# Other orders on each engine, the convolution's last tap by ScalarE, the samples' convolution on GpSimd, and the first norm's scale loaded first

## The chip, the cores and the metric

The kernel runs on the 8 cores of one Trainium2 chip. Each core does one prompt of the batch (2048 tokens behind 16 meta tokens) and 16 of the 128 samples; the cores exchange nothing. The metric is the device time of the slowest core, in microseconds.

## What is computed

One layer of a decoder trunk. With h a token's residual row (1024 wide, after an input LayerNorm):

```python
proj = h @ w_in   # x_lru 512 | g_lru 512 | q 256 | k 256 | v 512 | g_gla 512 | a_lr 16
u, conv_new = _causal_conv(x_lru, conv_buf, conv_w, conv_b)     # y = b + sum_j full[t+j]*w[j], 4 taps
hs, lru_hT = _rg_lru(u, lru_h0, ...)      # two block-diagonal gates, h = a_t*h + x_t over time
y_lru = hs * gelu(g_lru)
log_a = log_sigmoid(a_lr @ al_w + al_b) / 16                    # GLA: 4 heads, dk 64, dv 128
o = gated linear attention(q, k, v, log_a, state)               # S_new = exp(b_last)*S + k~^T v
y_gla = o * rsqrt(mean(o*o) + eps) * gn_g * silu(g_gla)
mix = concat(y_lru, y_gla) @ w_out
h = LN(alpha*h + mix);  h = LN(alpha*h + (silu(h@wg) * (h@wu)) @ wd)
```

The samples make one such step each from states that are given (`state_conv`: the three last inputs of the convolution, `state_lru`, `state_gla`).

## The kernel before

Every engine's instruction list is written out by hand, one function per engine (`sync_prog`, `pool_prog`, `pe_prog`, `act_prog`, `dve_prog`). An instruction that others wait for raises its engine's semaphore through `up(...)` under a name such as ("ev", "q", n, hp), and `w.wait_ge(*at(...))` waits for that name. Each engine works strictly in the order of its list, so the order of the calls in the five functions is the schedule; nothing plans it.

The prompt is done in four stages, n = 0 to 3, of 512 tokens (4 tiles or chunks of 128), in the loops `for n in range(NB)` of GpSimd, TensorE, ScalarE and VectorE. p = 4(n-1) is the first tile of the stage before, t_of(n+1, j) the j-th input tile of the next one. A stage:

- narrow projection "a" and its z (L843); four x projections `xl` of 128 channels, c = 0 to 3. ScalarE copies each from its PSUM bank into XL (L1198; the three columns ahead of it come from `tails`, L1186, L1191); in stage 0 also the samples' and the meta tokens' columns (L1202, L1203). VectorE's `conv(n, c)` makes U from XL in four passes: tap 0 with the bias (L1611), taps 1 to 3 (L1619); in stage 0 also four small ones for the samples (L1615, L1624). GpSimd's `ub` casts U to UB (L636).
- q and k for two head pairs; VectorE's `qk` evicts them, times the decays of ScalarE's `exps` (L1634 to L1651).
- TensorE's `gates(n, c)` (L833, L837) on UB; `wout(p)` (L823), the out projection of a tile of the stage before, which VectorE's `mix` adds (L1549) and measures (`stats`, L1528, L1531); `fin` (L1560, L1563) ends a LayerNorm, ScalarE's `cast` (L1148) makes it bf16, TensorE's `T` transposes it (L806), ScalarE or VectorE puts it into hT (L1157, L1541). GpSimd's `rstd` (L584, L587) gives the root, and waits for the statistics.
- v by tile (L796), evicted by `vev` in turn on ScalarE (tiles 0 and 2, L1299) and VectorE (1 and 3, L1706); `kt` transposes k, VectorE's `ktev` (L1710) evicts it.
- LRU: ScalarE's `decay` (L1285), VectorE's `a2` (L1672), ScalarE's `root` (L1291, L1293), GpSimd's `xmul` (L641), VectorE's `lscan` (L1688).
- GLA by chunk g = 4n + i: `score`, `mask` (L1732), `Pm` (k times v, L885), `statev` (L1723), ScalarE's `state` (Sb, L1330) and `silu` (L1306), `o_mm` (L922, L924), `square` (L1316), VectorE's `osg` and `rsum` (L1746, L1740), GpSimd's `ytk` (L655 to L664), TensorE's `yt` (L933), VectorE's `ytev` (L1751).
- the gelu gates (`gg`), ScalarE's `gelu` (L1341), VectorE's `yl` (L1700).

The samples' GLA state goes through GpSimd: `samp_decay` (L673) and `samp_kv` (L680, L685), each on 128x1024 f32; TensorE reads it in the next stage (`samp_o`, L943).

PSUM has eight banks; five are a ring (`room`), and a matmul group that takes a bank waits until what was in it is evicted. In stages 2 and 3 units of the FFN (`fill`, gate and up products, L957) are strewn between, for the first two quarters of the tokens; GpSimd orders their weights (L620). Behind stage 3 come the rest of gate and up, and the down product with the last norm (L1134, L1940 to L1956).

SP's queue issues its loads and stores in one order, each after its own waits: `load_x` waits until the slot's last tile is cast and stored, `load_S` brings the samples' state, `load_vb` the v rows of the samples. Weights go through GpSimd's queue (`load_win`).

## Time and profile before

| what | us |
|---|---|
| median of 3 runs | 942.65 (940.81 to 1051.14) |
| the profiled execution's own time | 941.55 |
| its span, slowest core | 939.7 (others from 927.1) |
| TensorE matmul busy in it | 807.0 |
| VectorE busy | 529.8 |
| ScalarE busy | 314.1 |
| GpSimd busy | 272.6 |

Times of rows are microseconds from the span's start unless marked ns. PE is TensorE's matmuls, PEld its weight loads, DVE is VectorE, ACT ScalarE, POOL GpSimd, SP the engine whose queue orders DMAs. In a wait "A <- B" engine A sat idle until B's instruction had ended.

### The profile page before, as it was taken

Reading aid. Unit: us, or ns where it says so; the run is one execution under the profiler, and the core shown is the slowest. Engines: PE = TensorE matmul, PEld = TensorE weight load, DVE = VectorE, ACT = ScalarE, POOL = GpSimd, SP = SyncE. Lnnn points to the kernel's source line nnn. Section 1 sums busy time; section 2 is a strip of 40 time slices with the busy share of each in tenths; the row PEclk is TensorE's granted clock in tenths of the full one; section 3 lists DMA queues with packets and bytes.
Section 4 is the critical chain, followed back from the end, with each engine's and each line's share of the span. In section 5 each row is a group of like instructions: output and inputs, shape, how many; then the busy total and the mean of one; then the engine's idle time right before and its main releaser. Section 6 shows DMA issues by size and latency. Waiting matters only on the chain.

```text
span 939.7 us, 13170 instructions; the slowest of 8 cores (927.1 to 939.7 us)
## 1 busy us (share of the span) xinstructions
PE 807.0 (86%) x4360; PEld 375.7 (40%) x4360; DVE 529.8 (56%) x776; ACT 314.1 (33%) x525; POOL 272.6 (29%) x347
## 2 busy tenths in 40 slices
PE   0685777986669978999999989999999999999993
PEld 0332332532225433444444444444444444444441
DVE  6586778886694765566465546522122225656564
ACT  1357235462342632563372351221212101111111
POOL 4423543153541232411142221110110004343343
PEclk9998788887878989999999999999999999999997
DMA  7996531323454555470636672499963252232211
GB/s 203 186 209 126 137 119 40 104 77 97 127 134 102 138 115 134 125 143 17 143 90 135 131 163 67 138 201 185 182 110 68 45 179 92 92 113 93 90 66 46
DMA packets 50625, 111.84 MB, mean 119 GB/s; under 512 B 7472, under 2 KB 25600, under 8 KB 50048
## 3 DMA queue, kind: packets, MB, share of 16 engines
q0 software_dynamic: 11744, 40.60, 26.3%
q1 hardware_dynamic: 33488, 65.56, 22.1%
q10 hardware_dynamic: 5328, 4.85, 1.6%
q8 instruction: 36, 0.59, 0.2%
q14 instruction: 29, 0.24, 0.1%
HBM read 119.05 MB, written 32.61 MB: 161 GB/s over the span
## 4 chain that ended last, share of the span: by engine, by line
PE 67%; DVE 12%; issue 6%; DMA 5%; ACT 5%; POOL 2%; SPq 1%; DVEq 0%; ACTq 0%; POOLq 0%
PE ps L957 32%; PE ps L1134 17%; PE ps L823 5%; PE ps L796 5%; PE ps L791 4%; DVE s_U L1619 2%; DMA s_wgu<-wgu 2%; DMA s_hTf<-sg 1%; PE ps L806 1%; DVE s_bst L1528 1%; DMA s_b<-ln_in_b 1%; PE ps L943 1%; ACT s_hb L1148 1%; DVE s_X L1560 1%; DMA h_d<-s_Rr 1%
## 5 line engine op out<-in xcount | busy, mean ns | idle before, releaser
L957 PE MATMUL ps<-s_hT,s_wgu 128*128 128x512 bf16 (+1 forms) x1760 | 328.2, 343 | 17.0 <-DMA s_wgu<-wgu 6.8
L957 PEld LDWEIGHTS ps<-s_hT,s_wgu 128*128 128x128 bf16 x1760 | 147.5, 99 | 188.8 <-issue 32.1
L1134 PE MATMUL ps<-s_wd,s_gT 128*128 128x512 bf16 (+1 forms) x748 | 161.8, 379 | 1.4 <-DVE s_gT L1765 1.4
L1359 ACT ACTIVATE s_stmp<-ps 128x512 f32<-128x512 f32 (+1 forms) x110 | 56.5, 514 | 197.7 <-PE ps L957 141.6
L1765 DVE TENSOR_TENSOR s_gT<-s_stmp,ps 128x512 bf16<-128x512 f32 (+1 forms) x73 | 38.8, 531 | 133.8 <-PE ps L957 124.2
L791 PE MATMUL ps<-s_hT,s_win 128*128 128x512 bf16 (+3 forms) x488 | 105.6, 371 | 4.3 <-DVE s_qbd L1641 1.7
L1134 PEld LDWEIGHTS ps<-s_wd,s_gT 128*128 128x128 bf16 (+1 forms) x748 | 72.6, 97 | 90.2 <-issue 2.4
L620 POOL DMA_DIRECT2D s_wgu<-wgu x52 | 29.4, 565 | 213.2 <-PE ps L957 156.8
L1502 ACT ACTIVATE s_dres<-s_dres,s_rs 128x512 f32<-128x512 f32 (+1 forms) x34 | 25.8, 806 | 141.7 <-POOL s_rs L769 141.7
L823 PE MATMUL ps<-s_wo,s_hT 128*128 128x512 bf16 (+1 forms) x272 | 68.8, 411 | 0.2
L796 PE MATMUL ps<-s_win,s_hT 128*128 128x512 bf16 (+1 forms) x272 | 68.0, 406 | 0.0
L791 PEld LDWEIGHTS ps<-s_hT,s_win 128*128 128x128 bf16 (+1 forms) x488 | 43.2, 101 | 59.4 <-issue 20.7
L1765 DVE TENSOR_TENSOR s_gst<-s_stmp,ps 128x512 bf16<-128x512 f32 x37 | 25.4, 686 | 62.6 <-PE ps L957 46.6
L806 PE MATMUL ps<-s_identb,s_hb 128*128 128x128 bf16 (+2 forms) x272 | 23.1, 234 | 40.7 <-ACT s_hb L1148 40.7
L584 POOL TENSOR_SCALAR s_rs<-s_mv 128x1 f32<-128x1 f32 (+2 forms) x34 | 14.2, 419 | 130.7 <-DVE s_mv L1531 130.6
L1954 DVE TENSOR_TENSOR s_dres<-s_dres,s_g 128x512 f32<-128x512 f32 (+1 forms) x17 | 19.6, 1155 | 55.3 <-ACT s_dres L1502 55.3
L1619 DVE SCALAR_TENSOR_TENSOR s_U<-s_XL,s_pvec,s_U 128x512 f32<-128x512 f32 (+1 forms) x48 | 43.3, 901 | 4.1 <-DVE s_U L1619 0.5
L823 PEld LDWEIGHTS ps<-s_wo,s_hT 128*128 128x128 bf16 (+1 forms) x272 | 28.0, 105 | 36.5 <-issue 11.2
L796 PEld LDWEIGHTS ps<-s_win,s_hT 128*128 128x128 bf16 (+1 forms) x272 | 26.3, 102 | 32.5 <-issue 7.8
L636 POOL CAST s_UB<-s_U 128x512 bf16<-128x512 f32 (+1 forms) x16 | 17.9, 1127 | 73.6 <-DVE s_U L1619 28.1
L806 PEld LDWEIGHTS ps<-s_identb,s_hb 128*128 128x128 bf16 (+2 forms) x272 | 18.8, 106 | 47.8 <-issue 43.6
L1549 DVE SCALAR_TENSOR_TENSOR s_Rr<-s_Rr,ps 128x512 f32<-128x512 f32 (+1 forms) x32 | 21.6, 684 | 24.4 <-PE ps L823 19.9
(164 smaller groups left out, 996.6 us busy)
## 6 DMA issues: line engine op xcount, KB each, us to landing
s_wgu<-wgu POOLq DMA_DIRECT2D x52, 512.0 KB, 7.0
h_d<-s_Rr SPq DMA_DIRECT2D x17, 512.0 KB, 5.5
s_dres<-h_d SPq DMA_DIRECT2D x16, 512.0 KB, 3.8
y_p<-s_dres SPq DMA_DIRECT2D x32, 256.0 KB, 2.2
h_d<-s_X SPq DMA_DIRECT2D x15, 512.0 KB, 2.8
s_Rr<-h_d SPq DMA_DIRECT2D x15, 512.0 KB, 4.3
s_X<-xp SPq DMA_DIRECT2D x14, 512.0 KB, 5.0
s_wd<-wd POOLq DMA_DIRECT2D x11, 512.0 KB, 13.5
```

What stands on the lines that cost most here:

```text
L620: e.dma_start(out=wgu[:, x, :, :, :].rearrange("p g k c -> p (g k c)"), in_=wgu_in[f]).then_inc(*land("ld_f%d" % x, "wgu", l))
L791: t = e.matmul(out, lhsT=wt[:, k, m0:m0 + m], rhs=hT[:, k, cols], start=(k == 0), stop=(k == 7))
L796: t = e.matmul(out, lhsT=hT[:, k, c0:c0 + m], rhs=wt[:, k, :], start=(k == 0), stop=(k == 7))
L806: i = e.transpose(out=pb[:, 128 * k:128 * k + P], in_=src[:P, 128 * k:128 * k + 128], identity=identb[:P, :P])
L823: t = e.matmul(ps[0:P, b, :], lhsT=hT[:, k, col:col + P], rhs=wo[:, k, 512 * half:512 * half + 512], start=(k == 0), stop=(k == 7))
L957: m = e.matmul(ps[:, b, 0:N], lhsT=wgu[:, x, g, k, :], rhs=hT[:, k, c0:c0 + N], start=(k == 0), stop=(k == 7))
L1134: t = e.matmul(ps[0:P, b, :], lhsT=gT[:, f, c0:c0 + P], rhs=wd[:, f, 512 * half:512 * half + 512], start=(f == 0), stop=(f == NF - 1))
L1359: e.activation(out=stmp[:, 0:N], in_=ps[:, M.bank("gu", f, t, 0), 0:N], func=AF.Silu).then_inc(*up("act_done", "ev", "gu", f, t, 0))
L1502: e.activation(out=t[:, cs], in_=t[:, cs], func=AF.Identity, scale=rs[:P, x, 0:1], bias=rs[:P, x, 1:2]).then_inc(*up("act_done", "nm2", ix ...
L1549: e.scalar_tensor_tensor(out=s[:P, cs], in0=s[:P, cs], scalar=ALPHA, in1=ps[0:P, M.bank("wo", u, half), :], op0=ALU.mult, op1=ALU.add).the ...
L1619: e.scalar_tensor_tensor(out=Uv, in0=XL[:, x, s0 - 16 + j:s0 - 16 + j + 544 - s0], scalar=CW(c, j), in1=Uv, op0=ALU.mult, op1=ALU.add).the ...
L1765: e.tensor_tensor(out=gst[:, u % 2, :] if inner else gT[:, f, o0:o0 + N], in0=stmp[:, 0:N], in1=ps[:, M.bank("gu", f, t, 1), 0:N], op=ALU. ...
```

## The change

What it does:

- SP: g0 and b0 (the first norm's scale and bias) are loaded ahead of the second x tile, and the third to fifth x tile, and what stands behind them, are issued after b0 has landed.
- ScalarE evicts each x projection twice: into XL, and times tap 3 plus bias into U. VectorE's `conv` adds taps 0 to 2, three passes.
- The samples' convolution is done on GpSimd for all channels at once, ahead of the first `ub`.
- `ktev` and all of `vev` go to ScalarE, ahead of the decays; the evictions of vm, vs and ktm (stage 0) and the first `state` move ahead: those between the decays and the roots, this behind the second root.
- Other places: TensorE's `wout(p)` stands between gates 0 and 1, `Pm(-1)` ahead of the samples' gate product, `wout(p + 3)` ahead of `yt`, `T` of the third next tile one step later. GpSimd's `samp_decay` stands behind the stage's last `ytk`. ScalarE squares the chunk before ahead of `silu`. VectorE does the next tile's statistics behind both `qk`, and the first chunk's mask and state ahead of the last `a2` (stages 0, 1) or ahead of the scans (2, 3).

Its core:

```diff
@@ sync_prog
         load_x(0)
-        load_x(1)
         for k, t in enumerate((g0, b0)):
...
+        load_x(1)
+        w.wait_ge(*at("gb0", 1))
         for t in (2, 3, 4):
@@ load_vb, ub, igate
-                w.wait_ge(*at("us", 3))
+                w.wait_ge(*at("us"))
@@ pool_prog
+        def samp_conv_old():
+            w.wait_ge(*at("sct"))
+            w.wait_ge(*at("pvec"))
+            taps = pvec[:, 0:32].rearrange("p (c e) -> p c e", e=8)
+            e.tensor_tensor(out=sct[:, :, :, :], in0=sct[:, :, :, :], in1=taps[:, :, 0:3].unsqueeze(3).to_broadcast([128, 4, 3, NS]),
+                            op=ALU.mult).then_inc(*up("pool_done", "sc0"))
...
+        def samp_conv_new():
+            taps = pvec[:, 0:32].rearrange("p (c e) -> p c e", e=8)
+            w.wait_ge(*at("xls", 3))
+            e.tensor_tensor(out=sct[:, :, 1, :], in0=xst[:, :, :], in1=taps[:, :, 3:4].to_broadcast([128, 4, NS]),
+                            op=ALU.mult).then_inc(*up("pool_done", "sc4"))
...
+            e.tensor_tensor(out=U[:, :, 0:16], in0=sct[:, :, 1, :], in1=sct[:, :, 0, :], op=ALU.add).then_inc(
+                *up("pool_done", "us"))
@@ pool_prog, the stage
             load_at(n, "start")
+            if n == 0:
+                samp_conv_old()
+                samp_conv_new()
...
-            if n == 0:
-                samp_decay(0)
             ytk(4 * n + 1)
...
-            if n == 1:
-                samp_decay(1)
...
             ytk(4 * n + 3)
             load_at(n, "y3")
-            if n == 0:
-                samp_kv(0, 0)
-            if n == 1:
-                samp_kv(1, 0)
+            if nx and n < 2:
+                samp_decay(n)
+                samp_kv(n, 0)
@@ pe_prog
             gates(n, 0)
-            gates(n, 1)
             if n >= 1:
                 wout(p)
+            gates(n, 1)
...
                 if n == 0 and i == 0:
+                    Pm(-1)
                     b = room("sgs")
...
                 if i == 3:
+                    if n >= 1:
+                        wout(p + 3)
                     yt(4 * n + 1)
-                    if nx:
-                        T(0, t_of(n + 1, 2))
             if n >= 1:
-                wout(p + 3)
                 T(1, p + 1)
...
                 if c == 1:
+                    if nx:
+                        T(0, t_of(n + 1, 2))
                     yt(4 * n + 2)
@@ act_prog, xl
-            e.activation(out=XL[:, x, 19:531], in_=ps[:, b, :], func=AF.Copy).then_inc(*up("act_done", "ev", "xl", n, c))
+            e.activation(out=XL[:, x, 19:531], in_=ps[:, b, :], func=AF.Copy).then_inc(*up("act_done", "xlm", n, c))
+            if n == 0:
+                w.wait_ge(*at("pvec"))
+            else:
+                w.wait_ge(*at("H", n - 1, c))
+            e.activation(out=U[:, c, 32:544], in_=ps[:, b, :], func=AF.Identity, scale=CW(c, 3), bias=CB(c)).then_inc(
+                *up("act_done", "ev", "xl", n, c))
@@ act_prog, the stage
             vev(4 * n)
+            vev(4 * n + 1)
...
             vev(4 * n + 2)
+            vev(4 * n + 3)
             fill(n, "kt")
+            ktev(n)
             for c in range(4):
                 decay(n, c)
+            if n == 0:
...
             root(n, 0)
             root(n, 1)
+            if n == 0:
+                state(0)
...
             for i in range(4):
                 g = 4 * n + i
+                if i >= 1:
+                    square(g - 1)
                 silu(g)
...
             if n >= 1:
                 evA(1, p + 1)
+            if nx:
+                cast(0, t_of(n + 1, 2))
             gelu(n, 1)
@@ dve_prog, conv
-            e.tensor_scalar(out=Uv, in0=XL[:, x, s0 - 16:s0 - 16 + 544 - s0], scalar1=CW(c, 0), scalar2=CB(c), op0=ALU.mult,
-                            op1=ALU.add).then_inc(*up("dve_done", "u", n, c, 0))
-            for j in range(1, 4):
-                w.wait_ge(*at("u", n, c, j - 1))
+            for j in range(3):
+                if j:
+                    w.wait_ge(*at("u", n, c, j - 1))
                 e.scalar_tensor_tensor(out=Uv, in0=XL[:, x, s0 - 16 + j:s0 - 16 + j + 544 - s0], scalar=CW(c, j), in1=Uv,
                                        op0=ALU.mult, op1=ALU.add).then_inc(*up("dve_done", "u", n, c, j))
@@ dve_prog, the stage
             conv(n, 2)
-            if nx:
-                stats(0, t_of(n + 1, 0))
             qk(n, 0)
             conv(n, 3)
-            qk(n, 1)
             if n >= 2:
                 evV(1, p - 1)
+            qk(n, 1)
             if nx:
-                fin(0, t_of(n + 1, 0))
+                stats(0, t_of(n + 1, 0))
             fill(n, "k")
             if n >= 1:
                 mix(p)
+            if nx:
+                fin(0, t_of(n + 1, 0))
...
             if n >= 1:
                 mix(p + 1)
+            fill(n, "w1")
+            if n == 0:
+                statev(-1)
+            if n < 2:
+                mask(4 * n)
+                statev(4 * n)
             a2(n, 2)
             a2(n, 3)
-            fill(n, "w1")
+            if n >= 2:
+                fill(n, "a0")
+                mask(4 * n)
+                statev(4 * n)
             lscan(n, 0)
```

## Rows read from the trace of the kernel before

**Rows 1.** The page, chain that ended last, share of the span by engine.
```profile
PE 67%; DVE 12%; issue 6%; DMA 5%; ACT 5%; POOL 2%; SPq 1%; DVEq 0%; ACTq 0%; POOLq 0%
```

**Rows 2.** Stretches: each engine us (instructions), then granted clock, DMA share, GB/s.
```profile
34.00:135.00 101.00, 74.05 (x470) 34.27 (x470) 70.24 (x134) 48.49 (x107) 34.98 (x36) 0.81 0.71 149
135.00:249.50 114.50, 83.86 (x413) 38.80 (x414) 91.39 (x121) 49.16 (x83) 45.20 (x47) 0.82 0.34 97
249.50:400.00 150.50, 129.38 (x641) 59.82 (x641) 97.96 (x134) 64.60 (x102) 46.82 (x60) 0.89 0.52 120
400.00:605.00 205.00, 196.23 (x1012) 90.76 (x1011) 119.99 (x172) 87.50 (x129) 46.16 (x60) 0.99 0.49 110
```

**Rows 3.** What TensorE waited for in stage 0: total us, times, longest.
```profile
PE ps L933 <- POOL s_ytok L664: 5.6, 2, 4.0
PE ps L885 <- DVE s_Stmp L1718: 5.3, 1, 5.3
PE ps L1054 <- ACT s_pk L1428: 5.2, 1, 5.2
...
PE ps L837 <- DVE s_qbd L1641: 2.4, 1, 2.4
```

**Rows 4.** The same for stage 1.
```profile
PE ps L933 <- POOL s_ytok L664: 10.1, 2, 6.6
PE ps L833 <- DVE s_qT L1634: 6.6, 2, 3.4
...
PE ps L904 <- DVE s_scm L1732: 3.8, 1, 3.8
```

**Rows 5.** The same for stage 2.
```profile
PE ps L957 <- ACT s_osq L1316: 5.0, 1, 5.0
PE ps L833 <- DVE s_qT L1634: 4.8, 1, 4.8
PE ps L833 <- DVE s_hT L1541: 4.4, 1, 4.4
```

**Rows 6.** Timeline of the start: start us, us, engine, what [idle before].
```profile
11.76 1.27 DVE L1560 SCALAR_TENSOR_TENSOR s_X<-s_X,s_mv,s_g 32x1024 f32<-32x1024 f32 x1 [4.04 <-DMA s_b<-ln_in_b]
```

**Rows 7.** Stretch 2 to 12 us, columns as in rows 2.
```profile
2.00:12.00 10.00, 0.00 (x0) 0.00 (x0) 3.27 (x8) 0.00 (x0) 2.91 (x6) 1.00 0.86 238
```

**Rows 8.** VectorE groups by shape, stages 0 to 3: busy us, mean ns, idle.
```profile
L1611 DVE TENSOR_SCALAR s_U<-s_XL,s_pvec 128x512 f32<-128x512 f32 x12 | 7.6, 636 | 1.0 <-ACT s_XL L1198 0.9
...
L1706 DVE CAST s_vtok<-ps 128x512 bf16<-128x512 f32 x8 | 5.5, 690 | 8.6 <-PE ps L796 8.5
...
L1710 DVE COPY s_ktok<-ps 128x1024 bf16<-128x1024 bf16 x4 | 2.7, 684 | 1.7 <-PE ps L858 1.7
```

**Rows 9.** ScalarE group by shape, the same.
```profile
L1198 ACT ACTIVATE s_XL<-ps 128x512 f32<-128x512 f32 x16 | 9.5, 591 | 0.0
```

**Rows 10.** Timeline of VectorE in stage 1.
```profile
147.22 2.46 DVE L1619 SCALAR_TENSOR_TENSOR s_U<-s_XL,s_pvec,s_U 128x512 f32<-128x512 f32 x3
...
151.61 5.82 DVE L1619 SCALAR_TENSOR_TENSOR s_U<-s_XL,s_pvec,s_U 128x512 f32<-128x512 f32 x3
157.35 1.28 DVE L1528 BATCH_NORM_STATS2 s_bst<-s_X 128x6 f32<-128x512 f32 x2
```

**Rows 11.** Timeline of GpSimd in stage 1.
```profile
151.19 2.06 POOL L680 TENSOR_TENSOR s_vbx<-s_vbx,s_ks 128x1024 f32<-128x1024 f32 x1
153.40 2.62 POOL L685 TENSOR_TENSOR s_hTf<-s_hTf,s_vbx 128x1024 f32<-128x1024 f32 x1
...
240.29 4.25 POOL L673 TENSOR_TENSOR s_hTf<-s_hTf,s_ess 128x1024 f32<-128x1024 f32 x2 [10.08 <-DMA s_hTf<-sg]
```

**Rows 12.** Timeline of ScalarE in stage 1.
```profile
182.70 2.92 ACT L1285 ACTIVATE s_A<-s_A,s_dvec 128x512 f32<-128x512 f32 x4
```

**Rows 13.** The chain in order of time, stage 1: start us, us, what.
```profile
164.78 6.17 PE ps L823 x16
170.95 3.45 PE ps L796 x16
```

108 lines of the change are left out of this document (45 added, 63 removed).

## The prediction

> **What bounds the kernel now.** I read the page first: two thirds of the chain that ended last is TensorE [rows 1]. Then the busy time by stretch, cut where the page's timeline shows TensorE starting the narrow projection of a new stage (34, 135, 249.5 and 400 us). It shows two kernels in one. Stage 3 and all behind it (the stretch from 400 us) keep TensorE busy: 196.2 of 205.0 us. Before that it is not the bound: it idles 101.0 - 74.1 = 27.0 us in stage 0, 114.5 - 83.9 = 30.6 in stage 1, 150.5 - 129.4 = 21.1 in stage 2, 8.8 in stage 3 [rows 2]. VectorE works 91.4 of stage 1's 114.5 us, more than TensorE. So the change can win only ahead of 400 us, about 87 us of idle at the very most, and in stage 1 the floor is VectorE. Third, TensorE's waits in each stage say what ends last: the projections' evictions by VectorE ahead of the gates, the GLA state behind the LRU scans, GpSimd's ytok [rows 3 to 5].
>
> **The start.** VectorE idles 4.04 us until b0 has landed and begins the first norm at 11.76 [rows 6]. Today 128 + 512 + 512 + 512 = 1664 KB are ordered up to b0, and three more x tiles share the engines with them. Behind the change g0 and b0 stand ahead of x1, and x2 to x4 are issued after b0's landing. VectorE's order still takes x1's statistics before the first norm, so all 1664 KB are needed: at the 238 GB/s of this stretch [rows 7] 7.0 us after the first bytes at 2, 9.0; statistics 1.5 (1.28 [rows 10] and the aggregate behind it) give 10.5, 1.2 us sooner. Best case: x1 lands with b0 at 8, 3 us. Worst: x2, now issued after the landing, is late for its statistics, a loss of 1. I take -1.
>
> **The convolution.** VectorE loses the first of four passes, 16 instructions of about 0.64 us (12 of them 7.6 us in all) [rows 8], and 16 small ones of the samples; ScalarE gains an eviction of the kind of 0.59 us for each [rows 9]. Two v evictions (0.69 each) and the k transpose's copy (0.68) leave VectorE in each stage too [rows 8]: 4 x 0.64 + 2 x 0.69 + 0.68 = 4.6 us less per stage on an engine that is the floor of stage 1, some 4 us more on ScalarE, which is idle half of it (49.2 of 114.5) [rows 2]. In the first two convolutions of a stage nothing is won, as the extra ScalarE pass stands where VectorE's stood (0.59 for 0.64). In the last two, VectorE has a backlog and the passes count. The samples' convolution on GpSimd now waits for all four x tiles of stage 0, so UB's first cast is some 8 us later; TensorE asks for it only after q and k, later still, so it costs nothing. Without that cover it would be up to those 8 us, once.
>
> **Gates of each stage.** TensorE waits there for VectorE's q and k evictions, 6.6 us in stage 1 [rows 4] and 4.8 + 4.4 in stage 2 [rows 5]. The next tile's statistics (1.28 at 157.35 and a small aggregate, 1.5) [rows 10] now stand behind both evictions, not ahead of the first, and two or three passes are gone before them: the first comes 1.5 + 0.64 = 2.1 us sooner, the second 2.8. And wout(p), 6.2 us of TensorE work [rows 13], moves between the two gate pairs, over the second wait. Replaying stage 1 by these durations, the first v matmul (170.95) [rows 13] comes at 165.7: -5.3. Stage 2: 3.1 of the first wait and all 4.4 of the second, -7.5. Stage 0 has no wout to hide behind; its waits there (2.4 and some 2 us in smaller ones) [rows 3] shrink by 3, but ScalarE's cast now holds up the v evictions behind it, and 1 us is left. Bounds: none of it to all of it (0 to -16 over the stages).
>
> **State before the scans.** statev(-1), mask and statev of a stage's first chunk stand ahead of the last a2 and the scans. In stage 0 two waits of 5.2 and 5.3 us [rows 3] are tied to this, to the evictions of vm, vs and ktm (now ahead of the roots) and to Pm(-1), moved ahead of the samples' gates. Against it: ScalarE's decays stood ahead of the k transpose and ran while TensorE did v (2.92 us at 182.70 in stage 1) [rows 12]. They now stand behind ktev and start only after it, so the roots and GpSimd's xmul come 3 to 4 us later relative to the transpose. Replayed, chunk 0's osg in stage 0 is 3.5 us sooner in all (that holds the 1 of the gates), the second mask of stage 1 another 1.2 sooner than the gates made it.
>
> **The samples' decay behind all ytk.** In stages 0 and 1 GpSimd multiplies the samples' state between two ytk, 4.25 us in stage 1 (and about as long in stage 0), there after 10.08 us of idle, most of it for the state's load [rows 11]. TensorE's waits for ytok, 5.6 and 10.1 us [rows 3, 4], are these. After the change ytk goes first: -4.5 in stage 0 (the block itself), -6.5 in stage 1 (its longest wait) [rows 4]. The load of stage 1's second half of the state also moves: the cast of the third next tile stands after the first gelu now, SP waits for it in load_x(13), and load_S of hp 1 is queued behind that. The state then lands perhaps 8 us later; nobody waits for it but GpSimd, whose UB cast of stage 2 is needed 20 us later. Without that cover it would cost up to 8. The decay and kv (9 to 10 us together) now run in one block over the Y products and the next stage's convolution.
>
> What that block does to VectorE: three passes of a convolution took 2.46 us alone and 5.82 beside GpSimd's 2.06 and 2.62 [rows 10, 11], so 3.4 of 4.7 us were lost. The block lay beside two-input VectorE work before as well, so I take nothing for the move. The Trainium skill (SBUF — State Buffer, "SBUF: two separate sides") says that a GpSimd operation that reads SBUF and a VectorE one with two SBUF inputs exclude each other for the whole instruction. By that rule all of the 9 to 10 us could be lost at the stage border, where row and my sum have two thirds of it; the sum would be some 3 us smaller for each of two stages, about 923.
>
> **The sum.** -1 at the start; stage 0: -3.5 and -4.5 = -8; stage 1: -5.3, -1.2, -6.5 and +1 for what the longer block takes back = -12; stage 2: -7.5; stage 3, where TensorE is short of work only 8.8 us, -1. Together -29.5. In stages 2 and 3 the later decays are not yet counted: 3.5 us later roots in each, of which fill units hide half, rounded up to +4. Net -25.5. The profiled execution took 941.55 us (span 939.7), so 916.0; the median shown is 942.65, 1.1 above it, so 917.
>
> **The rivals.**
> *The clock comes up as well.* In stages 0, 1 and 2 the granted clock is 0.81, 0.82 and 0.89 [rows 2]; behind the stalls of the gates 16 matmuls took 6.17 us, and the next 16 of the same size 3.45 [rows 13]. A mean of 0.81 means that 38% of the time was at the lower of the two levels (1.2, not 2.4 GHz); at TensorE's busy share about 28 us of work in stage 0, 30 in stage 1, 28 in stage 2, half of which would be given back: 43 us if all of it went. A third of that gives 917 - 14 = 903. For it: the stalls that go are those ahead of slow stretches. Against: VectorE is the floor in stage 1, and a faster TensorE would only wait. The Trainium skill (TensorE: Matmul & The Clock Gate, "What's actually happening") says that low clock is the default which activity lifts; by that the dense order would have it more.
> *Given back to VectorE and GpSimd.* As TensorE's waits go, VectorE's 91.4 - 4.6 = 87 us of stage 1 and the order of its queue end last, and only half of 29.5 is kept: 941.55 - 14.75 + 4, and 1.1, is 932. For it: VectorE idles little in stage 1 (23 us). Against: the waits [rows 3, 4] name single blocks, not load.
> *ScalarE's queue becomes the path (the other side).* Ahead of a stage's roots it gets four convolution evictions (2.4), a v eviction (0.6) and ktev (1.0), and the 2.92 of decays lose their cover. The roots are then 3.5 us late, the v evictions behind the cast hold TensorE's banks for 2.2, and the tiles of the next stage, cast and transposed later, cost 3: 8.7 x 4 = 35 against 25.5 won, 952. It decides if, in all four stages, TensorE finds its bank or the next stage's hT held by ScalarE. Against: ScalarE's half idle stages.
> *The change does not do what it says.* The moved waits were all hidden twice (each followed at once by the next), and only the start and 1 us are left: 940.
>
> **How the numbers follow.** Forecast 917: 0.48 (its own range 908 to 925). Clock 903: 0.18. Given back 932: 0.24. ScalarE 952: 0.06. Nothing 940: 0.04. The range from 899 to 938 leaves out the ScalarE case, part of the last and a tail below. 2% is 18.9 us, a bound of 923.8, about what a measurement of this kernel can tell from no change. Faster by more: nearly all of the forecast, the clock case and a little of "given back", 0.70. Within: 0.26. Slower by over 2% (above 961.5): a part of the ScalarE case, 0.04.
>
> **What would show it.** The first norm before 11 us; a first v matmul of stage 1 about 9 + 5 us sooner than 170.95 (at 156 to 157) and no wait of 3 us at the gates of stages 1 and 2; no ytok wait over 3 us in stages 0 and 1; stage 1 starting at about 126 and stage 2 at 228 to 230; the same length of everything behind 605 us. The argument is wrong if stage 0 or 1 is as long as now, if ScalarE is what TensorE waits for, or if the gain lies behind stage 3.

## The result, and the profile after

The changed kernel takes 933.23 us (median of 4 runs, 931.79 to 934.25) against 942.66 for the kernel before on the same chip. The ratio is 0.9905, 95% interval [0.9883, 0.9928]: faster by 0.95%, about 9 us. (Ratios here and below leave out executions in which the cores of a die ran slower at a lower clock, such as the one of 1051 us of the kernel before.) Forecast were 25.5 us and 917. The sign and the range (899 to 938) held; the size did not, and the time is that of the rival "given back to VectorE and GpSimd" (932), whose reason will turn out to be only partly the right one.

Where the time went is read best by stage. I cut each core's trace where TensorE starts the narrow projection of a stage (the down projection at its first product) and take the mean of the eight cores of the profiled execution:

| kernel | start | stage 0 | stage 1 | stage 2 | stage 3 and gate/up | down | span |
|---|---|---|---|---|---|---|---|
| before | 34.4 | 99.2 | 112.8 | 152.4 | 358.2 | 176.0 | 933.1 |
| after | 35.2 | 89.6 | 106.2 | 159.8 | 359.0 | 176.0 | 925.8 |
| forecast of the difference | -1 | -8 | -12 | -7.5 | -1 (+4 for decays in 2, 3) | 0 | -25.5 |
| measured | +0.8 | -9.6 | -6.6 | **+7.4** | +0.8 | 0 | -7.3 |

(Stage 3 is cut 3 us sooner, at the output product that runs among its narrow projection, in every kernel alike.)

Stage 0 gave a little more than was forecast, stage 1 half of it, and stage 2 became longer: some 15 us of the miss lie in that one cell (13 if half of the +4 is counted there). Core 3, the slowest of after, by stretches (columns as in [rows 2]):

```profile
35.40:124.70 89.30, 72.50 (x470) 33.22 (x471) 61.04 (x111) 53.26 (x114) 32.12 (x39) 0.85 0.79 167
124.70:232.10 107.40, 86.16 (x412) 40.82 (x412) 86.69 (x113) 53.23 (x89) 48.81 (x46) 0.84 0.28 83
232.10:393.60 161.50, 136.69 (x671) 62.63 (x672) 100.36 (x130) 72.57 (x114) 57.61 (x65) 0.90 0.58 131
393.60:599.00 205.40, 195.71 (x996) 90.09 (x995) 112.73 (x163) 89.95 (x133) 46.02 (x57) 0.98 0.46 108
```

VectorE has 91.4 us of work in stage 1 before [rows 2] and 86.7 after: the 4.6 us counted in the forecast did leave it. Stage 2 is different. By the means of the cores over it, VectorE has 99.8 us against 99.6, with one pass of each convolution and three evictions fewer; GpSimd went from 48.4 to 58.1, TensorE's idle time from 19.5 to 24.7 and its busy time from 132.9 to 135.1. In stage 1 the idle time did fall, from 30.0 to 20.9, but TensorE's busy time rose there too, from 82.8 to 85.3. (The third stretch of [rows 2] ends 4.7 us ahead of core 5's real end of stage 2, 404.7, so its numbers are a little small.)

What TensorE waited for in stage 0 of after (total us, times, longest), against [rows 3]:

```profile
PE ps L929 <- DVE s_scm L1750: 5.3, 1, 5.3
PE ps L913 <- ACT s_pk L1460: 3.4, 1, 3.4
...
PE ps L958 <- POOL s_ytok L691: 1.5, 2, 0.8
```

In stage 1, against [rows 4]:

```profile
PE ps L958 <- POOL s_rs L585: 3.9, 1, 3.9
PE ps L816 <- DVE s_hT L1580: 3.3, 1, 3.3
PE ps L868 <- DVE s_pk L1627: 2.8, 1, 2.8
PE ps L858 <- ACT s_vtok L1331: 2.7, 1, 2.7
```

In stage 2, against [rows 5]:

```profile
PE ps L982 <- DMA s_wgu<-wgu: 12.6, 3, 5.0
PE ps L848 <- DVE s_hT L1580: 5.7, 1, 5.7
PE ps L982 <- DVE s_hT L1580: 2.6, 1, 2.6
PE ps L831 <- ACT s_U L1228: 1.7, 1, 1.7
```

The waits for ytok, 5.6 and 10.1 us before, are down to 1.5 in stage 0. In stage 1 the longest, 6.6 us, is gone; the 3.9 us of L958 are still a wait for ytok, now for the stage's first chunk, though the view names the small instruction that GpSimd did next:

```profile
200.76 1.04 POOL L691 TENSOR_TENSOR s_ytok<-s_sgt,s_rms 128x512 bf16<-128x512 f32 x1 [0.44 <-POOL s_rms L685]
...
202.05 0.58 PE L958 MATMUL ps<-s_identb,s_ytok 128*128 128x128 bf16 x4 [3.85 <-POOL s_rs L585]
```

This wait is 3.0 to 3.9 us on every core; before, the first chunk's transposes hardly waited (0.1 us as a mean). In stage 1 the waits of 6.6 us for q at the gates are down to 1.6 (L848 and L858), and 3.3 us for a tile's eviction (L1580) replace 0.9. In stage 2 the two waits of 4.8 and 4.4 us at the gates have become one of 5.7 at the output product (L848) that was meant to cover them, and TensorE now waits 12.6 us for feed-forward weights. That wait was there before as well, and it was the longest of the stage:

```profile
PE ps L957 <- DMA s_wgu<-wgu: 6.8, 3, 4.0
```

By the means of the cores, TensorE's waits in stage 2 went like this: for evictions at the gates and the output product from 9.1 to 6.0 us, for weights from 4.5 to 9.3, for one more tile's eviction late in the stage from 0.1 to 3.1, the rest from 5.4 to 6.1. TensorE's timeline at both places, v of stage 1 and wout(4) of stage 2:

```profile
156.52 3.62 PE L821 MATMUL ps<-s_win,s_hT 128*128 128x512 bf16 x16
...
261.86 6.19 PE L848 MATMUL ps<-s_wo,s_hT 128*128 128x512 bf16 x16 [5.69 <-DVE s_hT L1580]
```

v comes at 156.5 as forecast. The start, on VectorE's timeline, against [rows 6]:

```profile
11.08 1.29 DVE L1567 BATCH_NORM_STATS2 s_bst<-s_X 128x6 f32<-128x512 f32 x2 [5.59 <-DMA s_X<-xp]
...
12.65 1.27 DVE L1599 SCALAR_TENSOR_TENSOR s_X<-s_X,s_mv,s_g 32x1024 f32<-32x1024 f32 x1
```

Now x1 is what the first norm waits for, and it begins 0.9 us later than on core 5 of before, not sooner. Single cores scatter over some 3 to 5 us here; the means of the eight are 12.3 and 11.6.

The border of stages 1 and 2 (232.1) is the place to look at. GpSimd:

```profile
236.56 4.57 POOL L700 TENSOR_TENSOR s_hTf<-s_hTf,s_ess 128x1024 f32<-128x1024 f32 x2 [10.77 <-DMA s_hTf<-sg]
241.09 2.34 POOL L707 TENSOR_TENSOR s_vbx<-s_vbx,s_ks 128x1024 f32<-128x1024 f32 x1
243.58 2.62 POOL L712 TENSOR_TENSOR s_hTf<-s_hTf,s_vbx 128x1024 f32<-128x1024 f32 x1
...
255.08 1.89 POOL L707 TENSOR_TENSOR s_vbx<-s_vbx,s_ks 128x1024 f32<-128x1024 f32 x1 [2.99 <-DMA s_vbx<-vs_d]
257.11 2.60 POOL L712 TENSOR_TENSOR s_hTf<-s_hTf,s_vbx 128x1024 f32<-128x1024 f32 x1
```

and VectorE in the same time:

```profile
239.28 7.47 DVE L1654 SCALAR_TENSOR_TENSOR s_U<-s_XL,s_pvec,s_U 128x512 f32<-128x512 f32 x3
...
247.81 2.73 DVE L1654 SCALAR_TENSOR_TENSOR s_U<-s_XL,s_pvec,s_U 128x512 f32<-128x512 f32 x3
...
255.57 5.54 DVE L1654 SCALAR_TENSOR_TENSOR s_U<-s_XL,s_pvec,s_U 128x512 f32<-128x512 f32 x3
261.04 0.68 DVE L1580 COPY s_hT<-ps 128x1024 bf16<-128x1024 bf16 x1
```

The state of the second head pair is there only at 236.56, 111.8 us behind the start of stage 1 (105.1 before, by [rows 11] and core 5's start of stage 1 at 135.2). So the whole block of decay and the first half of kv, 9.5 us, runs inside stage 2, beside conv(2, 0), whose three passes take 7.47 us where conv(2, 1) takes 2.73. The second half of kv hits conv(2, 3). Behind that stands the copy at 261.04, which frees the bank of T(1, 3); 0.14 us after its end TensorE starts wout(4). I read three suspects from this: the order of evictions and norms, GpSimd's block, and the weights that GpSimd asks for behind it.

### The profile page after: what moved, and what is told of

Same layout as the page of the kernel before. It is cut to its first block, busy times and chain, and to the rows that moved or that the text cites. A ratio compares the mean times of both kernels' runs of the same rounds, so it can differ in the third digit from the quotient of the medians.

```text
span 930.9 us, 13155 instructions; the slowest of 8 cores (920.8 to 930.9 us)
## 1 busy us (share of the span) xinstructions
PE 811.7 (87%) x4360; PEld 377.4 (41%) x4360; DVE 511.3 (55%) x732; ACT 333.3 (36%) x557; POOL 286.4 (31%) x353
## 4 chain that ended last, share of the span: by engine, by line
PE 66%; DVE 9%; ACT 9%; issue 7%; DMA 6%; POOL 2%; ACTq 0%; DVEq 0%; SPq 0%; POOLq 0%
PE ps L982 30%; PE ps L1159 17%; PE ps L816 5%; PE ps L821 4%; PE ps L848 4%; DMA s_win<-w_in 2%; DMA s_wgu<-wgu 2%; DVE s_U L1654 1%; PE ps L968 1%; ACT s_A L1317 1%; DMA g_d<-s_gst 1%; ACT s_S L1323 1%; DVE s_bst L1567 1%; PE ps L831 1%; DVE s_X L1599 1%
## 5 line engine op out<-in xcount | busy, mean ns | idle before, releaser
L982 PE MATMUL ps<-s_hT,s_wgu 128*128 128x512 bf16 (+1 forms) x1760 | 327.7, 343 | 18.3 <-DMA s_wgu<-wgu 12.6
L816 PE MATMUL ps<-s_hT,s_win 128*128 128x512 bf16 (+3 forms) x488 | 110.9, 384 | 10.0 <-DVE s_hT L1580 3.3
L1396 ACT ACTIVATE s_stmp<-ps 128x512 f32<-128x512 f32 (+1 forms) x110 | 56.6, 514 | 169.6 <-PE ps L982 117.2
L1159 PEld LDWEIGHTS ps<-s_wd,s_gT 128*128 128x128 bf16 (+1 forms) x748 | 72.6, 97 | 90.3 <-issue 2.4
L1541 ACT ACTIVATE s_dres<-s_dres,s_rs 128x512 f32<-128x512 f32 (+1 forms) x34 | 25.8, 806 | 141.7 <-POOL s_rs L794 141.7
L821 PE MATMUL ps<-s_win,s_hT 128*128 128x512 bf16 (+1 forms) x272 | 70.5, 417 | 3.5 <-ACT s_sgt L1343 1.8
L848 PE MATMUL ps<-s_wo,s_hT 128*128 128x512 bf16 (+1 forms) x272 | 64.2, 390 | 7.0 <-DVE s_hT L1580 5.7
L1654 DVE SCALAR_TENSOR_TENSOR s_U<-s_XL,s_pvec,s_U 128x512 f32<-128x512 f32 (+1 forms) x48 | 49.9, 1040 | 10.6 <-ACT s_U L1235 3.7
L831 PE MATMUL ps<-s_identb,s_hb 128*128 128x128 bf16 (+2 forms) x272 | 22.2, 229 | 35.8 <-ACT s_hb L1173 32.7
L585 POOL TENSOR_SCALAR s_rs<-s_mv 128x1 f32<-128x1 f32 (+2 forms) x34 | 16.8, 494 | 116.9 <-DVE s_mv L1570 116.8
L848 PEld LDWEIGHTS ps<-s_wo,s_hT 128*128 128x128 bf16 (+1 forms) x272 | 26.6, 100 | 39.9 <-issue 11.8
L668 POOL TENSOR_TENSOR s_U<-s_U,s_S 128x512 f32<-128x512 f32 (+1 forms) x16 | 24.0, 1510 | 59.7 <-ACT s_S L1325 57.1
L788 POOL TENSOR_SCALAR s_rs<-s_mv 128x1 f32<-128x1 f32 (+1 forms) x17 | 3.7, 221 | 107.3 <-DVE s_mv L1973 107.3
```

Of the source, the lines that this page charges most:

```text
L668: e.tensor_tensor(out=U[:, c, lo(n):544], in0=U[:, c, lo(n):544], in1=S[:, c % 2, lo(n):544], op=ALU.mult).then_inc(*up("pool_done", "X", ...
L816: t = e.matmul(out, lhsT=wt[:, k, m0:m0 + m], rhs=hT[:, k, cols], start=(k == 0), stop=(k == 7))
L821: t = e.matmul(out, lhsT=hT[:, k, c0:c0 + m], rhs=wt[:, k, :], start=(k == 0), stop=(k == 7))
L831: i = e.transpose(out=pb[:, 128 * k:128 * k + P], in_=src[:P, 128 * k:128 * k + 128], identity=identb[:P, :P])
L848: t = e.matmul(ps[0:P, b, :], lhsT=hT[:, k, col:col + P], rhs=wo[:, k, 512 * half:512 * half + 512], start=(k == 0), stop=(k == 7))
L982: m = e.matmul(ps[:, b, 0:N], lhsT=wgu[:, x, g, k, :], rhs=hT[:, k, c0:c0 + N], start=(k == 0), stop=(k == 7))
```

## The experiments

Every ratio is against runs of the kernel before on the same chip; stages are means of eight cores of the profiled execution, as above. How far a single profile can be trusted shows in runs whose edit leaves a stage alone: in those stage 0 lies between 89.2 and 90.5 us and stage 1 between 106.0 and 106.9, but stage 2 is 1.8 us shorter than after's in a4, which only changes the first loads. So differences of stage 2 under 2 us say nothing by themselves. The cuts of code below show what an edit does to the order and leave out conditions that only choose the stage.

| run | ratio [95%] | start | stage 0 | stage 1 | stage 2 | span |
|---|---|---|---|---|---|---|
| after | 0.9905 [0.9883, 0.9928] | 35.2 | 89.6 | 106.2 | 159.8 | 925.8 |
| a1_evict_first | 0.9906 [0.9868, 0.9943] | 35.7 | 89.2 | 106.5 | 156.8 | 923.0 |
| a2_decay_first | 0.9882 [0.9832, 0.9931] | 35.1 | 87.2 | 104.3 | 158.7 | 920.9 |
| a3_square_last | 0.9987 [0.9967, 1.0006] | 35.0 | 93.6 | 108.7 | 160.0 | 931.5 |
| a4_start_back | 0.9907 [0.9875, 0.9938] | 34.3 | 89.8 | 106.7 | 158.0 | 924.3 |
| a5_samp_back | 1.0051 [1.0032, 1.0069] | 35.1 | 93.7 | 117.2 | 156.0 | 937.5 |
| b1_tile_evict | 0.9929 [0.9905, 0.9953] | 35.5 | 90.2 | 106.0 | 160.4 | 927.8 |
| b2_conv_back | 0.9986 [0.9967, 1.0004] | 35.0 | 91.2 | 106.8 | 162.6 | 931.7 |
| b3_four | 0.9825 [0.9782, 0.9869] | 34.0 | 87.5 | 104.5 | 157.2 | 917.5 |
| c1_wout_back | 0.9966 [0.9946, 0.9985] | 35.1 | 89.7 | 109.7 | 159.8 | 929.7 |
| c2_third_back | 0.9926 [0.9900, 0.9952] | 34.8 | 91.3 | 109.0 | 155.0 | 924.6 |
| c3_old_late | 0.9938 [0.9912, 0.9964] | 34.9 | 90.5 | 106.0 | 157.0 | 924.1 |
| c4_decay1_back | 1.0029 [1.0012, 1.0046] | 35.1 | 89.8 | 118.0 | 155.3 | 934.6 |
| d1_fin_back | 0.9890 [0.9866, 0.9914] | 35.2 | 90.9 | 101.4 | 155.9 | 919.6 |
| d2_small_block | 0.9841 [0.9823, 0.9859] | 35.0 | 90.3 | 106.9 | 150.2 | 917.6 |
| d3_five | 0.9788 [0.9762, 0.9815] | 34.2 | 87.5 | 99.4 | 152.8 | 909.0 |
| d4_five_third | 0.9765 [0.9744, 0.9786] | 34.3 | 87.4 | 100.1 | 152.2 | 908.6 |

### First group: one order undone at a time

**a1.** VectorE frees the bank of T(1, p - 1) one instruction group sooner.

```diff
             qk(n, 0)
-            conv(n, 3)
             if n >= 2:
                 evV(1, p - 1)
+            conv(n, 3)
             qk(n, 1)
```

> The changed kernel with one edit: VectorE evicts the transposed tile p-1 (stages 2 and 3) ahead of conv(n, 3), not behind it. Bank theory: wout(p), moved between the gate pairs to cover the second wait, takes the bank of that transpose, so TensorE's 5.7 us wait of stage 2 falls below 1.5; stage 2 (161.5 us from its narrow projection to the next one's in the profile, mean of the cores 159.8) becomes 4 to 5 us shorter, the whole 0.995 to 0.996 of the changed kernel (about 929 us). Rival (late decays and late weights set stage 2): the wait shrinks, the time comes back as waits for FFN weights, stage 2 changes by less than 1.5 us. Stages 0 and 1 as they are under both.

Stage 2 fell by 3.0 us, less than the 4 to 5 expected, stages 0 and 1 stayed, and the whole can't be told from after. The wait for the tile's bank is gone (0.2 us as a mean of the cores, 5.1 in after), but in its place the same output product waits for the second q eviction, which still stands behind conv(2, 3):

```profile
PE ps L848 <- DVE s_qT L1663: 4.1, 1, 4.1
```

**a2.** ScalarE's four decays go ahead of the fourth v eviction.

```diff
             vev(4 * n + 2)
+            for c in range(4):
+                decay(n, c)
             vev(4 * n + 3)
             fill(n, "kt")
             ktev(n)
-            for c in range(4):
-                decay(n, c)
```

> The changed kernel with one edit: ScalarE's four decays stand right behind the third v eviction again, ahead of the fourth one and of ktev. Late-decay theory: the decays behind the k transpose make roots and GpSimd's xmul 4 us later, and the loads of FFN weights stand behind xmul and hlast in GpSimd's queue, so here TensorE's wait for weights in stage 2 (12.6 us) falls to 7 to 9 and stage 2 is 3 to 5 us shorter; stages 0 and 1 are 1 to 3 us shorter each. Rival (square and silu order, or the gates): stage 2 moves by less than 1.5 us. In stages 0 and 1 it could also lose: v's fourth tile and the k transpose are evicted up to 3 us later.

Stages 0 and 1 fell by 2.4 and 1.9 us: the later decays cost about that there. Stage 2 fell by 1.1, which is under the scatter and well under the 3 to 5 expected; the interval of the whole overlaps after's.

**a3.** The square of o goes back behind silu and state, as before.

```diff
-                if i >= 1:
-                    square(g - 1)
                 silu(g)
 ...
                 if g < 15:
                     state(g + 1)
+                if i >= 1:
+                    square(g - 1)
```

> The changed kernel with one edit: ScalarE squares the chunk before behind silu and state again, as in the kernel before. Order theory: square waits for o of the chunk before, which TensorE does behind a fill unit that waits for weights; silu and the fill's silu stand behind it and hold banks (VectorE's waits for stmp rose from 15.5 to 47.5 us). Then stage 2 is 2 to 4 us shorter here, and stages 0 and 1 are 1 to 2 us longer, since ytok comes later. Rival (the held banks are covered by the other ring banks): stage 2 within 1 us, and the loss of stages 0 and 1 alone is left, the whole 1 to 3 us longer.

Stage 0 +4.0, stage 1 +2.5, stage 2 +0.2, the whole back to the time of before. An edit that the forecast did not price is worth 6 to 7 us. That it cost stage 2 something, as I expected, did not show.

**a4.** The first loads in the old order.

```diff
         load_x(0)
+        load_x(1)
         for k, t in enumerate((g0, b0)):
             ...
-        load_x(1)
-        w.wait_ge(*at("gb0", 1))
```

> The changed kernel with the old order of the first loads (x1 ahead of g0 and b0, no wait for their landing). Theory: stage 0 started 0.8 us later than before as a mean of the cores (35.2 against 34.4), since VectorE now waits for x1 and then for x2, x3, x4; with the old order stage 0 starts 0.5 to 1.5 us sooner and the whole is that much shorter. Rival (the forecast's: the new order wins 1 us, and the 0.8 is scatter between cores): stage 0 starts 0.5 to 1.5 us later.

The start is 0.9 us shorter, 34.3 as before (34.4). The five profiles with the old order (before, a4, b3, d3, d4) all start stage 0 at 34.0 to 34.4, those with the new one at 34.8 to 35.7. The whole shows no difference (0.9907).

**a5.** GpSimd's decays go back between the ytk of stages 0 and 1.

```diff
                 rstd(1, p + 2)
+            if n == 0:
+                samp_decay(0)
             ytk(4 * n + 1)
 ...
             load_at(n, "y2")
+            if n == 1:
+                samp_decay(1)
 ...
-            if nx and n < 2:
-                samp_decay(n)
+            if n < 2:
                 samp_kv(n, 0)
```

> The changed kernel with GpSimd's samp_decay back between two ytk (stages 0 and 1) and samp_kv where it was. Theory (the block moved, it did not go): GpSimd's busy time in stage 2 falls from 58 to 48 us as a mean of the cores, stage 1 gets 4 to 6 us longer (the ytok wait of 6.6 us back), stage 0 3 to 5 us longer, and stage 2 3 to 5 us shorter, since decay and kv no longer lie over its convolutions; the whole 4 us longer than the changed kernel. Rival (the block costs stage 2 nothing, as forecast): stage 2 moves by less than 1.5 us, the whole is 8 to 10 us longer, near the kernel before.

Stage 0 +4.1, stage 1 +11.0 (twice what I expected), stage 2 -3.8, the whole slower than before. In stage 1 the old wait is back and longer:

```profile
PE ps L961 <- POOL s_ytok L691: 12.6, 2, 12.4
```

So this move is the largest gain of the change, and part of it is paid for in stage 2.

### Second group: the late wait, the ScalarE tap, and a sum

**b1.** The eviction of the third next tile goes ahead of a feed-forward unit in the gelu phase.

```diff
-            fill(n, "gg1")
             if nx:
                 evV(0, t_of(n + 1, 2))
+            fill(n, "gg1")
             ytev(4 * n + 2)
```

> The changed kernel with one edit: VectorE evicts the transpose of the third next tile ahead of the fill unit of gg1, not behind it. TensorE waits 2.6 us for that eviction near the end of stage 2 on every core. Bank theory: this wait goes, stage 2 is 2 to 2.6 us shorter, the whole 0.997 to 0.998 of the changed kernel. Rival: the wait turns into one for weights (the last load is ordered behind ytok), stage 2 within 1 us. Stages 0 and 1 have no fill units there and stay.

Stage 2 160.4: nothing. The late wait stayed, its cause was another.

**b2.** The convolution's last tap returns to VectorE (four passes, ScalarE only copies).

```diff
-            e.activation(out=U[:, c, 32:544], in_=ps[:, b, :], func=AF.Identity, scale=CW(c, 3), bias=CB(c)).then_inc(
-                *up("act_done", "ev", "xl", n, c))
 ...
-            for j in range(3):
+            e.tensor_scalar(out=Uv, in0=XL[...], scalar1=CW(c, 0), scalar2=CB(c), op0=ALU.mult, op1=ALU.add)
+            for j in range(1, 4):
```

> The changed kernel with the convolution back on VectorE: one eviction by ScalarE, four VectorE passes, the samples' part still on GpSimd. Theory of the forecast (VectorE has a backlog, its passes count): stages 0, 1 and 2 are each 1 to 2.5 us longer, VectorE busy +2.5 us in each, ScalarE -2.5. Rival (the second eviction holds the bank and delays the next step as much as the pass did; TensorE's waits for ScalarE's U and elast of 1.7 and 1.0 us came with it): each stage within 1 us, stage 2 perhaps 1 shorter, the whole within 2 us of the changed kernel.

Stages 0, 1 and 2 are longer by 1.6, 0.6 and 2.8 us; ratio 0.9986. The tap on ScalarE is worth 5 to 8 us in all; how it divides over the stages is within the scatter, but for stage 0.

**b3.** a1, a2, a4 and b1 together.

> The changed kernel with four edits together: eviction of tile p-1 ahead of conv(n, 3), decays back behind the third v eviction, the third next tile's eviction ahead of gg1's fill, the old order of the first loads. If the parts add (-3.0 of the first in stage 2; -2.4, -1.9 and -1.1 of the second in stages 0, 1 and 2; -2.4 of the third; -0.9 of the fourth at the start) the span's mean over the cores falls from 925.8 by 11 to 12, to 914. If they share a cover, as weights that come late would be, stage 2 gets only 3 to 4 us shorter in place of 6.5, and the mean is 917 to 918.

0.9825: faster than either kernel. The span fell by 8.3 us, not by the 11 to 12 of a full sum: 2.4 of that sum were b1's, which is worth nothing, and in stage 2 a1 and a2 gave 2.6 together where they gave 4.1 one by one. In stages 0 and 1 (-2.1 and -1.7) a2's gain is kept.

### Third group: which part of the change makes stage 2 longer

**c1.** wout(p) back behind both gates.

```diff
             gates(n, 0)
+            gates(n, 1)
             if n >= 1:
                 wout(p)
-            gates(n, 1)
```

> One part undone: the output product of the first tile of the next half goes back behind both gate products, in stages 1, 2 and 3; all else as after. Theory A (the bank sets the wait in stage 2: the instruction behind gates(2,0) waits for a bank whose eviction stands behind conv(2,3) on VectorE, whichever instruction it is): stage 2 within 1.5 us of after's 159.8, the 4.3 to 6.0 us wait of the output product shows again at gates(2,1), and stage 1 within 1.5 us of 106.2. Theory B (as forecast, the output product covers a wait of the gates for the convolution): stage 1 longer by about 5 us and stage 2 by 4 to 7 us, the whole by some 10 us, ratio about 1.00. Whole by A: 933 us, ratio 0.990.

What TensorE waited for in stage 2 of this kernel:

```profile
PE ps L858 <- DVE s_hT L1580: 4.0, 1, 4.0
```

and in stage 1:

```profile
PE ps L858 <- DVE s_qT L1663: 3.8, 2, 2.6
```

Stage 2 is unchanged (159.8), and the wait now stands at the gates (L858), with the same releaser, the eviction L1580. Whatever comes there second waits for this bank. In stage 1, where no T(1, p - 1) is in flight, the move did hide a wait, and undoing it costs 3.5 us. Theory A holds for stage 2, and a smaller B for stage 1.

**c2.** Transposes, cast and eviction of the third next tile back into the last chunk step, on three engines.

```diff
                     yt(4 * n + 1)
+                    if nx:
+                        T(0, t_of(n + 1, 2))
 ...
                 if c == 1:
-                    if nx:
-                        T(0, t_of(n + 1, 2))
                     yt(4 * n + 2)
```

(and cast, evA and evV of the same tile in the same way, `ytev(g - 2)` ahead of the statistics again, and wout(p + 3) behind the loop).

> One part undone on three engines together: the transposes of the third tile of the next stage, its casts and its evictions go back from the gelu phase into the last step of the chunk loop, and the output product of p + 3 back behind the loop; all else as after. Theory A (this move costs: in stage 1 the transpose of the fourth tile waits 3.3 us for a bank, in stage 2 the feed-forward fill waits 2.6 us at 146 to 150, both for VectorE's evictions at the end of the gelu phase): these two waits go, stage 1 shorter by 2 to 3 us and stage 2 by 2 to 3 us, whole about 928 us, ratio 0.985. Theory B (the move pays, since the last chunk step of before waited 4 to 5 us for exponentials and masks there): stages 0 and 1 each longer by 2 to 4 us, stage 2 the same, whole 938 us, ratio 0.996.

Stage 0 +1.7, stage 1 +2.8, stage 2 -4.8; between the theories. The move pays ahead of the border; the late wait of 2.6 us stayed, so my reason for it was again the wrong one. Nor are the 4.8 us all its own: as stage 1 ended later, GpSimd's work in stage 2 fell from 58.1 to 54.6 us, so part of the block had run by then. In d4, where the tile goes back in stage 2 alone, 0.6 us are left.

**c3.** Old orders from stage 2 on: c1 and c2 for n >= 2, and on VectorE these (the next tile's statistics and the first mask too). Decays, squares and the evictions that went to ScalarE stay as in after.

```diff
             conv(n, 3)
-            if n >= 2:
-                evV(1, p - 1)
             qk(n, 1)
+            if n >= 2:
+                evV(1, p - 1)
 ...
-                fin(0, t_of(n + 1, 3))
             yl(n, 0)
 ...
                 evV(1, p + 1)
+                fin(0, t_of(n + 1, 3))
             yl(n, 1)
```

> Stages 2 and 3 alone get the old orders back on TensorE, ScalarE and VectorE where the two kernels differ (output product behind both gates, third next tile in the last chunk step, statistics ahead of the query scaling, first mask behind both a2 pairs); stages 0 and 1 stay as after, and so do the ScalarE tap, its evictions, and GpSimd's block at the border. Theory A (the 7.4 us that stage 2 lost come from the new orders there): stage 2 falls from 159.8 to 153 to 155 us in the mean of the cores, whole about 927 us, ratio 0.984. Theory B (they come from what isn't an order of these three: GpSimd's 9.7 us more work in stage 2, with the convolution's passes at 1040 ns beside it and the feed-forward weights asked for later): stage 2 stays at 158 to 160, and the waits for feed-forward weights stay at 10 us or more; whole within 2 us of 933.

Stage 2 157.0: neither 153 to 155 nor 158 to 160. These orders explain 2.8 of 7.4 us. The wait for the bank stayed (5.1 us on core 3), the late 2.6 us went.

**c4.** Only samp_decay(1) goes back ahead of the last ytk of stage 1.

```diff
             load_at(n, "y2")
+            if n == 1:
+                samp_decay(1)
             if n >= 1:
                 rstd(1, p + 3)
             ytk(4 * n + 3)
```

> GpSimd only, second head pair only: samp_decay(1) goes back ahead of the last ytk of stage 1; samp_decay(0) stays at the end of stage 0, and both first halves of samp_kv behind the last ytk. Theory A (the block's place at the border of stages 1 and 2 both earns in stage 1 and costs in stage 2, as the run with the whole block back showed: stage 1 +11.0, stage 2 -3.8): stage 1 longer by 7 to 11 us with the wait for ytok back at about 116 us, stage 2 shorter by 2 to 4 us, stage 0 as after; whole about 939 us, ratio 0.998. Theory B (the wait in stage 1 came from samp_decay(0) standing in stage 0 and its late load): stage 1 within 2 us of 106, stage 2 shorter by 3 us, whole about 930.

Stage 1 +11.8, stage 2 -4.5, stage 0 as after: theory A. This one placement carries nearly all of a5 on both sides. GpSimd in this kernel:

```profile
236.38 3.75 POOL L700 TENSOR_TENSOR s_hTf<-s_hTf,s_ess 128x1024 f32<-128x1024 f32 x2 [15.71 <-DMA s_hTf<-sg]
```

The state lands at nearly the same time as in after (236.56); GpSimd stands idle 15.7 us for it, and the last ytk and stage 1 with it.

### Fourth group: two causes measured by themselves

**d1.** c3 had removed the late wait, and among its orders was one that no other run had touched: the norm of the fourth next tile. On VectorE's timeline of after,

```profile
377.16 1.28 DVE L1599 SCALAR_TENSOR_TENSOR s_X<-s_X,s_mv,s_g 128x1024 f32<-128x1024 f32 x1
378.55 1.30 DVE L1602 SCALAR_TENSOR_TENSOR s_X<-s_X,s_rs,s_b 128x1024 f32<-128x1024 f32 x1
...
380.98 0.68 DVE L1580 COPY s_hT<-ps 128x1024 bf16<-128x1024 bf16 x1
```

and on TensorE's

```profile
381.80 3.61 PE L982 MATMUL ps<-s_hT,s_wgu 128*128 128x512 bf16 x16 [2.58 <-DVE s_hT L1580]
```

the two passes stand ahead of the copy that frees the bank. d1 puts them back behind it:

```diff
             rsum(4 * n + 3)
-            if nx:
-                fin(0, t_of(n + 1, 3))
             yl(n, 0)
             fill(n, "gg0")
             if n >= 1:
                 evV(1, p + 1)
+            if nx:
+                fin(0, t_of(n + 1, 3))
             yl(n, 1)
```

> VectorE only: the second half of the norm of the next stage's fourth tile (two passes, 2.6 us) goes back from ahead of the first gated product behind the eviction of the T(1, p + 1) bank, in stages 0, 1 and 2. Theory A (this order holds the bank: on core 3 of after the passes run from 377.16 to 379.85, the eviction stands behind them at 380.98, and TensorE waits 2.58 us until 381.80): the wait of 2.6 us late in stage 2 goes and stage 2 is shorter by 2 to 2.6 us; the 3.3 to 3.5 us wait at 99 to 103 us of stage 1 falls to under 1.5 and stage 1 is shorter by 1.5 to 2.5 us; stage 0 unchanged within 1; whole about 929 us, 4 us under after. Theory B (the passes fill time that VectorE has anyway and the fourth tile's cast then comes later): stages 1 and 2 within 1 us of after, the wait only moves to the fourth tile's transpose.

VectorE of d1 at the same place:

```profile
366.84 0.69 DVE L1580 COPY s_hT<-ps 128x1024 bf16<-128x1024 bf16 x1
367.44 1.28 DVE L1599 SCALAR_TENSOR_TENSOR s_X<-s_X,s_mv,s_g 128x1024 f32<-128x1024 f32 x1
```

and TensorE:

```profile
368.44 1.89 PE L982 MATMUL ps<-s_hT,s_wgu 128*128 128x512 bf16 x8 [0.87 <-DMA s_wgu<-wgu]
```

The bank is free before TensorE asks; what is left is 0.9 us for weights. Stage 2 fell by 3.9 us and stage 1 by 4.8, twice what I expected there (stage 0 rose by 1.3). Ratio 0.9890 [0.9866, 0.9914], overlapping after's; the mean span is 6.2 us shorter. In stage 1 the same copy (L1580) freed the bank 3.3 us late, and the product behind it then ran slowly; after and d1:

```profile
225.02 5.30 PE L816 MATMUL ps<-s_hT,s_win 128*128 128x512 bf16 x16 [3.30 <-DVE s_hT L1580]
...
218.85 3.61 PE L816 MATMUL ps<-s_hT,s_win 128*128 128x512 bf16 x16 [0.93 <-DVE s_hT L1580]
```

**d2.** GpSimd's block for the second head pair on 16 of 128 columns; the kernel leaves out the other 112 columns of these heads' sample states.

```diff
-                e.tensor_tensor(out=Sx(half), in0=Sx(half),
-                                in1=ess[...].unsqueeze(2).to_broadcast([128, 8, 128]),
+                m = 128 if hp == 0 else 16
+                e.tensor_tensor(out=Sx(half)[:, :, 0:m], in0=Sx(half)[:, :, 0:m],
+                                in1=ess[...].unsqueeze(2).to_broadcast([128, 8, m]),
```

> After, but for the second head pair GpSimd's block of the sample states (the decay and both halves of kv) works on 16 of 128 columns: the final sample states and sample outputs of these two heads are then left unfinished, all waits, loads and stores stay. It takes some 10 us of GpSimd's time out of the border of stages 1 and 2. Theory A (this block, placed at the border, is what makes stage 2 long, by running beside the convolution and by holding the norms and casts behind it in GpSimd's queue): the conv passes in stage 2 fall from 1040 to some 950 ns, the 4.3 to 6.0 us wait of the output product to 2.6 us, the waits at 0 and 16 us go, stage 2 falls from 159.8 to 153 to 155.5 us; stages 0 and 1 within 1 us; whole about 928 us. Theory B (stage 2 is long by the three engines' orders and by the feed-forward weights behind xmul and hlast): stage 2 falls by less than 2 us.

VectorE at the border in d2:

```profile
236.56 2.62 DVE L1656 SCALAR_TENSOR_TENSOR s_U<-s_XL,s_pvec,s_U 128x512 f32<-128x512 f32 x3
...
249.25 2.45 DVE L1656 SCALAR_TENSOR_TENSOR s_U<-s_XL,s_pvec,s_U 128x512 f32<-128x512 f32 x3
251.62 0.68 DVE L1582 COPY s_hT<-ps 128x1024 bf16<-128x1024 bf16 x1
```

and TensorE's waits in stage 2:

```profile
PE ps L984 <- DMA s_wgu<-wgu: 10.7, 3, 5.4
PE ps L984 <- DVE s_hT L1582: 2.6, 1, 2.6
PE ps L850 <- DVE s_hT L1582: 2.4, 1, 2.4
```

conv(2, 0) takes 2.62 us, not 7.47, conv(2, 3) 2.45, not 5.54, and the wait of wout(4) is 2.4, not 5.7. Stage 2 fell by 9.6 us to 150.2, more than the 4.3 to 6.8 expected, and 2.2 under before's; stages 0 and 1 moved under 1. Theory A: the block makes stage 2 long. Two ways lead from the block to stage 2, though, and d2 takes both away. One is VectorE, slowed beside it. The other is GpSimd's own queue, in which the loads of feed-forward weights stand behind the block and behind the UB casts, so they are ordered sooner as well; the third of them in after and in d2:

```profile
273.33 0.65 POOL L647 DMA_DIRECT2D s_wgu<-wgu  x1
...
261.34 0.65 POOL L647 DMA_DIRECT2D s_wgu<-wgu  x1
```

That is 41.2 and 30.4 us behind the stage's start (40.1 and 30.6 as means of the cores; 40.2 before). TensorE still waits for weights 10.7 us, so the block is not why it waits for them at all; but which part of the 9.6 us came through earlier weights is not told apart. Of the 9.6, 6.1 are idle time and 3.4 busy time of TensorE.

**d3.** a1, a2, a4 and d1 in one kernel.

> Four small orders together on after: VectorE's eviction of T(1, p - 1) ahead of conv(n, 3); the four decays ahead of the fourth v eviction; the norm of the fourth next tile back behind the T(1, p + 1) eviction; the old order of the first loads. Theory A (their gains add up, since each frees another wait): stage 0 by 2.5 us, stage 1 by 4 us, stage 2 by 5 to 6 us, start by 1 us under after's, whole 920 to 923 us, ratio 0.979. Theory B (the bound after is one that all of them share, GpSimd's block and the weights behind it): no better than b3_four's 0.9825, since what one frees the next wait takes.

Stage 0 -2.1, stage 1 -6.8, stage 2 -7.0, start -1.0; 918.81 us (median of 4), ratio 0.9788. Theory A: a2 and d1 gave 6.7 in stage 1 one by one, a1, a2 and d1 8.0 in stage 2.

**d4.** d3, and in stage 2 alone the third tile as in c2.

> As d3_five, and in stage 2 alone the third next tile's transposes, cast and eviction back in the last chunk step. Theory A (in stage 2 that step waits for weights anyway, so the transposes cost nothing there and TensorE's busy time falls by 1 to 2 us, as in c3_old_late): stage 2 another 1 to 2 us shorter than d3_five. Theory B: no difference, within 1 us.

Stage 2 another 0.6 us shorter: no difference to d3, theory B. It has the lowest median of all, 916.67 us (914.18 to 918.24), ratio 0.9765 [0.9744, 0.9786], which overlaps d3's. By stretches, core 3:

```profile
33.55:120.62 87.07, 70.21 (x471) 32.80 (x471) 61.74 (x111) 53.08 (x114) 32.79 (x40) 0.88 0.82 170
120.62:219.65 99.03, 80.06 (x414) 39.72 (x413) 85.51 (x113) 52.77 (x89) 46.10 (x45) 0.90 0.29 86
219.65:376.50 156.85, 133.96 (x671) 62.52 (x671) 100.59 (x130) 74.88 (x116) 58.62 (x65) 0.91 0.60 136
```

What TensorE still waits for in its stage 2:

```profile
PE ps L981 <- DMA s_wgu<-wgu: 12.6, 4, 5.5
PE ps L847 <- DVE s_qT L1670: 4.5, 1, 4.5
```

GpSimd's block (GpSimd has 58.6 us of work in stage 2 here, 57.6 in after) and the weights are untouched by it; d2 is the measure of what the first could give.

## Why the prediction was right and wrong

**The start (-1, measured +0.8).** The bound on the other side held, with another late transfer than the one I named: not x2 but x1, ordered behind g0 and b0, lands last, at 11 us and not at 9. The 1664 KB were priced at the 238 GB/s of the old order; in the new one the stretch from 2 to 12 us moved 206 GB/s. Undone (a4), 0.9 us come back.

**Convolution (no term of its own).** "In the last two VectorE has a backlog and the passes count": right in kind. Undone (b2), 5 to 8 us.

**Stage 0 (-8, measured -9.6).** The waits named did shrink: ytok 5.6 to 1.5, the state's 5.3 away, pk 5.2 to 3.4, with 5.3 for the first mask new. The block behind all ytk is worth 4.1 (a5), forecast 4.5. But 4.0 us are the square ahead of silu (a3), which the forecast never mentions. So the sum is good partly by luck: a term that I left out, against a later decay (2.4, a2).

**Stage 1 (-12, measured -6.6).** The gates gave 3.5 by c1 for the output product alone (forecast 5.3 with the evictions; v comes 31.8 us after the stage's start against 35.8). The block is worth more than its 6.5: put back, 11 to 12. Against it, the first chunk's ytok came 2.7 us later in the stage (75.9 against 73.2, means of the cores), though v came 3.8 sooner: GpSimd's xmul, behind the later decays and roots, ends 4.3 later. That is the new wait of 3.9 us, where I had written "no ytok wait over 3 us". Missing was a cost: the norm of the fourth next tile ahead of a bank's eviction, 4.8 us by d1. Neither the list of changes nor the cuts of the diff ahead of the prediction name this move, and I did not ask which bank stood behind those two passes. With it undone stage 1 is 11.4 us shorter than before, close to the forecast, but not by the forecast's sum alone: TensorE's idle time had fallen by 9.1 us already in after, and 3.9 of d1's 4.8 are busy time.

**Stage 2 (-7.5, measured +7.4): the step that failed.** It is the sentence "3.1 of the first wait and all 4.4 of the second", together with "I take nothing for the move". The waits there fell by 3.1 us, not by 7.5 (9.1 to 6.0, means of the cores): the first nearly went, the second stayed (4.4 before, 5.1 after). (The 3.1 has no working either: the steps ahead of it give 2.1 and 2.8.) First, the wait of 4.4 us in [rows 5] has L1541 as its releaser, a tile's eviction, not q. It was a wait for a PSUM bank, and the next instruction that takes a bank has it, output product or gates alike (c1: no difference in stage 2). The row said so, and I read it as a wait for q since it stood at the gates. Second, I had the later landing of the state (7 us later, forecast 8) and concluded that "nobody waits for it but GpSimd". Nobody waits for the block's result, but VectorE and GpSimd's own queue pay for its place: by d2 the block costs stage 2 9.6 us as it stands, by c4 4.5 of them are for the decay running at the border and not a few microseconds sooner. (The second half of kv lay beside a convolution before as well, so d2 takes away more than the move had added.) My reason for zero, that it lay beside two-input work before as well, was true and no measure: before, the decay ran while TensorE stood waiting for ytok anyway. Third, the norm once more, 3.9 us by d1. Taken off, d1's and d2's amounts would leave 146.3, 6 us under before; that is an estimate from two runs and was not run itself.

That GpSimd slows VectorE was in the forecast, by [rows 10, 11], at 3.4 us lost of 4.7 beside it; here 5.0 us of conv(2, 0) were lost (7.47 for 2.46) beside 6.9 us of GpSimd's block (from 239.28, the end of the decay and both passes of kv, to 246.20). The Trainium skill (SBUF — State Buffer, "SBUF: two separate sides") has the two exclude each other for whole instructions, and I weighed it as 3 us a stage, outside the sum; the trace agrees in direction, with about 72% of the overlap lost and not all of it, and the stage paid more than either number. What VectorE does late at the border frees TensorE's next bank, which is one way for that; weights that are ordered later are the other.

**Stages 2 and 3, later decays (+4).** 1.1 us in stage 2 (a2), within the scatter; stage 3 with all behind it became 0.8 longer. The term was too large there, in a sum that erred the other way, and in stages 0 and 1 it was 2.4 and 1.9.

**The rivals.** "Given back" has the time, 932. Its reason (the order of VectorE's queue ends last) fits what a1, d1 and d2 show; its price, half of everything in every stage, does not: stage 0 kept all and stage 2 gave back more than it had. "ScalarE's queue becomes the path" did not come as a whole: its later decays cost 4.3 us in stages 0 and 1 (a2), and its other edits (tap, square) earned. "The clock comes up": the granted clock of stage 0 rose from 0.82 to 0.86 (mean of cores) and of stage 1 from 0.82 to 0.84, but TensorE's busy time in stage 0 stayed (72.1 and 71.8 us) and in stage 1 it rose, so the clock gave nothing there.

**Open.** How the 7.4 us of stage 2 divide exactly is not settled: the effects of d1, c4, c2 and a1 overlap (all act on the same few evictions) and can't be summed to it. The largest new wait by the means, 4.8 us more for feed-forward weights, was not tried by itself: no run orders the weights sooner and leaves the block where it is. TensorE's busy time rose by 2.5 us in stage 1 and 2.2 in stage 2; d1 took back the first, d2 and c3 the second, and which of c3's orders did is not told apart. The block in a third place, beside work of VectorE that reads PSUM, was not tried.

## What to carry to other kernels

Read the releaser of a wait, not its place: a wait "for the gates" that an eviction ends is a wait for a bank. Another product put there hides it only if its own bank is free (stage 1, 3.5 us); where the next bank is the one that is held, it waits just as long (stage 2). Ask what stands ahead of that eviction on its own engine, since two norm passes in the wrong place cost 4 us in each of two stages. Work that nobody waits for is not free on GpSimd: it costs where it meets VectorE, and here most at a stage border, where TensorE's next banks and GpSimd's own loads stand behind it. And price every hunk of the diff, the small ones too: the two that were not priced (a square, a norm) were worth some 7 us each, with opposite signs.

## What the runs showed of the hardware

Three convolution passes took 2.46 to 2.73 us alone and 5.54 to 7.47 beside GpSimd's float32 products, whose own times stretched as well (the decay 3.75 us in c4, where VectorE stood idle, 4.57 in after). Making TensorE's waits shorter also raised its clock where I had not counted on it: in d1, stage 1 went from a granted clock of 0.839 to 0.884 (means of the cores), and 3.9 of its 4.8 us are TensorE's busy time (85.3 to 81.4), not idle time. The two lines under d1 show it at one place: behind an idle of 3.30 us the 16 products took 5.30 us, at a granted clock of 0.67 (225.0 to 230.2), and behind 0.93 us 3.61, at 1.00 (218.8 to 222.5). So the rival of the clock was real, one reordering further on.
